# One subtraction per weight block instead of two: DVE's low parts in a two-layer fp32 decoder kernel

## The chip, the core and the metric

The kernel runs on one core of a Trainium2 chip. The metric is device time in microseconds (us) from one launch to its end; the time of a kernel is the median of its runs. The engines are named as in the profile: PE is TensorE's matmul and PEld its weight load, DVE is VectorE, ACT is ScalarE, POOL is GpSimd, SP is the engine that issues the weight loads.

## What is computed

Two decoder layers work on 288 tokens (256 of a prompt and 8 sequences of 4), all in fp32. Layer 0 mixes tokens with a retention and a short convolution, layer 1 with a gated linear recurrence (HGRN2); after each mixer comes a PEER block, a mixture over 16384 tiny experts:

```python
hn  = rmsnorm(x) * (1 + scale) + shift
x   = x + gate1 * mixer(hn @ w_in) @ w_out
hn  = rmsnorm(x) * (1 + scale2) + shift2
q   = hn @ wq                       # product keys, top 16 of 128, twice, then top 16 of 256
act = gelu(u[eid] . hn)             # eid: the 16 chosen experts of each head
x   = x + gate2 * sum(softmax(vals) * act * v[eid])
```

The kernel computes the expert products densely: all of `u @ hn`, then a gate that is zero except at the chosen experts, then all of `gate @ v`.

## The kernel before, in words

**Weight blocks.** Every large weight matrix is cut into blocks of 128 partitions x 1024 fp32 (8 square pieces of 128x128). There are 620 blocks that go through the split described next: `ab_in` 28, `ab_out` 8, `wq` 16, `u` 128 and `v` 128 for layer 0, `hg_in` 32, `hg_out` 8, `wq`, `u` and `v` again for layer 1. A further 96 blocks of conditioning weights are multiplied as they are. SP loads each block (512 KB) into one of four slots of `raw` (line 327), waiting until the low part of the block four places earlier has been made.

**The split.** A product is made as three products of fp32r values. ACT copies the block to its high part, in two halves of 512 columns (`high_half`, line 425, semaphore `high_ready`). DVE subtracts the high part from the raw block and so makes the low part, also in two halves (`low`, lines 658 to 664, semaphore `low_ready`, one count per half). `spl` holds two blocks, each with its high and low part. ACT may write a half of the high part of block n when PE has ended the same half of block n-2 (`half_done`, line 423).

**The products.** For each of the 8 pieces PE runs three matmuls of 288 columns (lines 1187 to 1189): high weights with high input, high with low, low with high. The pieces come in the order k = 0 to 7. Before k = 0 PE waits until the first half's low part is there, before k = 4 until the second half's is (lines 1202 to 1203 in `linear`, 1426 to 1427 for `v`):

```python
if k % 4 == 0:
    pe.wait_ge(low_ready, i * 8 + (2 * (SPLIT[name] + s) + k // 4 + 1))
```

**Order on ACT while PE makes `u`, `wq`, `ab_in` and `hg_in`** (`read_out`, lines 437 to 448). When PE has ended block n-2, ACT reads that block's result out of PSUM (line 520 with Gelu for `u`, line 487 for the others), then copies the second half of block n, then the first half of block n+1. The steps are unrolled by four in a hardware loop. Where the function of the loop's first read-out asks for it, the engine executes a table load (ACT_TABLE_LOAD) in front of it, once in each round of the loop. During `u`, between the read-outs of blocks 95 and 96, ACT also takes an Exp for the gates (line 523).

**Order on DVE.** During the first part of `u`, DVE ranks the keys (`topk`, lines 953 to 1053) and makes low parts in between, at places written out by hand (`feed`, which calls `split_low`). Afterwards, and in the other products, it makes the low parts alone (`only_split`). During `v` it alternates a block's low part with the low part of the gates of one expert (`weight_low`, line 1126), which PE also waits for. The first block of `ab_in` and of `ab_out` are made outside these loops (lines 689 and 1154).

Of the kernel before, what the change touches and what calls it, by code (L numbers as in the profile page):

```python
# [24 lines left out]
F32 = mybir.dt.float32  # L25
F32R = mybir.dt.float32r
U32 = mybir.dt.uint32
ALU = mybir.AluOpType
# [30 lines left out]
HALF = D_MODEL // 2  # L59
# [44 lines left out]
def trunk(nc, t):  # L104

    with ExitStack() as ctx:
        def sb(name, shape, dt=F32):
            return ctx.enter_context(nc.sbuf_tensor(name, shape, dt))

        def sem(name):  # L110
            return ctx.enter_context(nc.semaphore(name))
# [3 lines left out]
        raw = sb("raw", [P, RING, D_MODEL])  # L115
        spl = sb("spl", [P, 2, 2, D_MODEL], F32R)
# [130 lines left out]
        high_ready, low_ready, half_done = sem("high_ready"), sem("low_ready"), sem("half_done")  # L247
# [390 lines left out]
        def _(dve):  # L638
# [18 lines left out]

            def low(number, slot):

                for part in range(2):  # L660
                    dve.wait_ge(high_ready, number * 2 + (part + 1))
                    cols = slice(HALF * part, HALF * part + HALF)
                    dve.tensor_tensor(spl[:, slot % 2, 1, cols], raw[:, slot, cols],  # L663
                                      spl[:, slot % 2, 0, cols].bitcast(F32), ALU.subtract).then_inc(low_ready, 1)

            def split_low(name, i, s):

                if (nxt := after(name, i, s)) is not None:
                    low(nxt[0], (s + 1) % 4)
# [13 lines left out]
            def norm(j, k):  # L683

                part = 24 * (j % 2)
                if j == 0:
                    mean_root(j)
                    dve.wait_ge(ada_read, 2 * 4)
                    low(0, 0)
                gain = norm_g[:, j, :, None].broadcast_to([P, KC, NS])  # L690
                link(dve.tensor_scalar(amp[:], mod[:, part + 8:part + 16, :], 1.0, None, ALU.add))
                link(dve.tensor_tensor(amp[:], amp[:], gain, ALU.mult))
                if j > 0:
                    mean_root(j)
                by_seq = h[:, :, T_PROMPT:T].rearrange("p k (s j) -> p k s j", j=L_SEQ)
                for c in range(PAIRS):
                    pair = slice(2 * c, 2 * c + 2)
                    link(dve.tensor_tensor(h[:, pair, :], x[:, pair, :], rstd[:, None, :].broadcast_to([P, 2, T]), ALU.mult))
                    for n in (2 * c, 2 * c + 1):
                        dve.tensor_scalar(h[:, n, 0:T_PROMPT], h[:, n, 0:T_PROMPT], amp[:, n, 0:1], mod[:, part + n, 0:1],  # L700
                                          ALU.mult, ALU.add)
                        ins = dve.tensor_tensor(by_seq[:, n], by_seq[:, n], amp[:, n, 1:9, None].broadcast_to([P, N_SEQ, L_SEQ]), ALU.mult)
                    link(ins)
                    for n in (2 * c, 2 * c + 1):
                        ins = dve.tensor_tensor(by_seq[:, n], by_seq[:, n], mod[:, part + n, 1:9, None].broadcast_to([P, N_SEQ, L_SEQ]), ALU.add)
                    ins.then_inc(h_ready, 1)
                    if c > 0:
                        low_input(k, c - 1)
                low_input(k, PAIRS - 1)
# [399 lines left out]
            def peer(l):  # L1109
# [12 lines left out]
                if l == 0:  # L1122
                    low(SPLIT["v0"], 0)
# [440 lines left out]
```

## Time and profile before

| | us |
|---|---|
| runs: median of 3 (lowest to highest) | 2834.19 (2831.55 to 2838.06) |
| the profiled execution's own time | 2838.84 |
| its span, from the first to the last instruction | 2837.3 |
| PE busy | 2561.5 |
| DVE busy | 1794.1 |
| ACT busy | 1349.4 |
| POOL busy | 183.9 |

The span is one profiled execution; 1.5 us lie around it. Times in a timeline count from the span's start. "Granted clock" is the share of TensorE's full clock that the chip allowed in a stretch. In a timeline row stand start, duration, engine, line, operation, output and inputs, and the count of merged instructions; in brackets, the idle time of the engine just before the instruction and what ended it. Matmuls overlap: each lasts some 0.29 us and one starts every 0.13 us.

### The profile page before, as it was taken

The page shows a single profiled execution, that of the slowest core. Times are in us where ns is not written, and L with a number is a line of the kernel's source. Part 1 is how long each engine was busy: PE and PEld are TensorE (multiplying, and loading weights), DVE is VectorE, ACT ScalarE, POOL GpSimd, SP SyncE. Part 2 cuts the span into 40 slices and gives each one's busy share as a digit, 9 for nine tenths or more (in the row PEclk, how much of TensorE's full clock was granted, in tenths as well). Part 3 has the DMA queues.
Part 4 walks back from the last instruction along what each step waited for, and adds up shares of the span by engine and source line. Part 5 has one row for each costly group of instructions (what it writes and reads, how often), then busy time and mean ns, then how long its engine had stood idle before and what let it go on. Part 6 is the DMA issues. An engine that isn't in the chain of part 4 may idle for free.

```text
span 2837.3 us, 55687 instructions
## 1 busy us (share of the span) xinstructions
PE 2561.5 (90%) x17972; PEld 2407.4 (85%) x17972; DVE 1794.1 (63%) x4076; ACT 1349.4 (48%) x2491; POOL 183.9 (6%) x201
## 2 busy tenths in 40 slices
PE   6996899999987899999797968999999767999996
PEld 3963899999965699999796858999999756999996
DVE  2436569884479755555546875588844798555554
ACT  2512345555556545545454223455556544555553
POOL 1000000000034200000000000000000243000000
PEclk7976899999999999999898878999999978999998
DMA  6544444545544355455342104445454200555542
GB/s 239 165 168 169 135 135 159 166 148 164 162 154 155 135 183 167 163 164 168 122 163 75 59 37 143 140 157 163 148 169 157 81 0 20 182 163 167 166 163 83
DMA packets 108412, 401.05 MB, mean 141 GB/s; under 512 B 12384, under 2 KB 12528, under 8 KB 107200
## 3 DMA queue, kind: packets, MB, share of 16 engines
q1 hardware_dynamic: 103104, 375.44, 40.3%
q0 software_dynamic: 5248, 24.88, 2.4%
q8 instruction: 29, 0.48, 0.1%
q14 instruction: 31, 0.25, 0.0%
HBM read 389.62 MB, written 10.65 MB: 141 GB/s over the span
## 4 chain that ended last, share of the span: by engine, by line
PE 80%; DVE 13%; issue 3%; DMA 2%; ACT 1%; DVEq 1%; SPq 0%; POOL 0%; ACTq 0%; POOLq 0%
PE ps L1187 22%; PE ps L1189 22%; PE ps L1188 22%; PE ps L1413 4%; DVE onehot L1093 3%; DMA raw<-in_ada_w 2%; PE ps L1216 2%; DVE spl L663 1%; PE ps L1333 1%; DVE big L1099 1%; PE ps L1349 1%; PE ps L1362 1%; PE ps L1252 1%; DVE big L1044 1%; DVE big L1039 1%
## 5 line engine op out<-in xcount | busy, mean ns | idle before, releaser
L1187 PE MATMUL ps<-hs,spl 128*128 128x288 f32 x4960 | 1482.5, 299 | 76.0 <-DVE hs L715 45.9
L1188 PE MATMUL ps<-hs,spl 128*128 128x288 f32 x4960 | 1473.7, 297 | 0.0
L1189 PE MATMUL ps<-hs,spl 128*128 128x288 f32 x4960 | 1471.2, 297 | 0.0
L663 DVE TENSOR_TENSOR spl<-raw,spl 128x512 fp32r<-128x512 f32 x1240 | 843.1, 690 | 833.7 <-ACT spl L425 831.3
L425 ACT ACTIVATE spl<-raw 128x512 fp32r<-128x512 f32 x1240 | 772.9, 630 | 631.6 <-PE ps L1189 631.1
L1187 PEld LDWEIGHTS ps<-hs,spl 128*128 128x128 f32 x4960 | 940.8, 190 | 89.5 <-issue 58.2
L1189 PEld LDWEIGHTS ps<-hs,spl 128*128 128x128 f32 x4960 | 943.7, 190 | 0.0
L1188 PEld LDWEIGHTS ps<-hs,spl 128*128 128x128 f32 x4960 | 942.4, 190 | 0.0
L1413 PE MATMUL ps<-hs,onehot 128*128 128x128 f32 x1152 | 209.4, 329 | 94.0 <-DVE onehot L1093 70.0
L1413 PEld LDWEIGHTS ps<-hs,onehot 128*128 128x128 f32 x1152 | 172.7, 224 | 134.8 <-issue 57.7
L1093 DVE TENSOR_SCALAR onehot<-iota,choice 128x128 f32<-128x128 f32 x576 | 240.8, 481 | 5.5 <-PEq L1402 4.4
L370 POOL TENSOR_TENSOR hs<-iota,choice 128x512 fp32r<-128x512 f32 x144 | 153.9, 1069 | 1174.9 <-ACT big L520 1002.8
L520 ACT ACTIVATE big<-ps 128x288 f32 (+1 forms) x256 | 105.4, 412 | 178.1 <-PE ps L1189 177.5
L534 ACT ACTIVATE hs<-hs 128x512 fp32r<-128x512 f32 x144 | 90.7, 630 | 86.6 <-PE ps L1413 77.6
L1126 DVE TENSOR_TENSOR hs<-big,hs 128x288 fp32r<-128x288 f32 x256 | 115.6, 452 | 0.6 <-ACT hs L544 0.6
L544 ACT ACTIVATE hs<-big 128x288 fp32r (+1 forms) x256 | 109.6, 428 | 4.6 <-DVEq L1107 4.6
L520 ACT ACT_TABLE_LOAD x62 | 79.5, 1283 | 63.2 <-PE ps L1189 63.1
L1099 DVE TENSOR_TENSOR big<-big,ps 128x512 f32 x144 | 97.6, 678 | 13.8 <-PE ps L1413 12.5
L1216 PE MATMUL ps<-raw,cs 128*32 128x512 f32 x384 | 74.2, 723 | 28.2 <-DMA raw<-in_ada_w 19.3
L531 ACT ACTIVATE hs<-hs 128x512 fp32r<-128x512 f32 x144 | 88.8, 617 | 3.2 <-POOL hs L370 3.1
L487 ACT ACTIVATE big<-ps 128x288 f32 (+1 forms) x92 | 37.9, 412 | 95.9 <-PE ps L1189 95.8
L1216 PEld LDWEIGHTS ps<-raw,cs 128*32 128x32 f32 x384 | 12.6, 121 | 69.3 <-DMA raw<-in_ada_w 36.2
(223 smaller groups left out, 1287.7 us busy)
## 6 DMA issues: line engine op xcount, KB each, us to landing
raw<-in_peer_u SPq DMA_DIRECT2D x256, 512.0 KB, 3.4
raw<-in_peer_v SPq DMA_DIRECT2D x256, 512.0 KB, 3.3
raw<-in_ada_w SPq DMA_DIRECT2D x96, 512.0 KB, 4.8
raw<-in_peer_wq SPq DMA_DIRECT2D x32, 512.0 KB, 3.3
raw<-in_hg_w_in SPq DMA_DIRECT2D x32, 512.0 KB, 3.4
raw<-in_ab_w_in SPq DMA_DIRECT2D x28, 512.0 KB, 3.4
raw<-in_ab_w_out SPq DMA_DIRECT2D x8, 512.0 KB, 5.3
big<-in_state_hgrn POOLq DMA_DIRECT2D x8, 512.0 KB, 3.9
```

Of the source, the lines that this page charges most:

```text
L370: pool.tensor_tensor(apart[:, g % 2], iota[:, None, :].broadcast_to([P, 4, P]), choice[:, 1, bass.ds(i * TOKENS + 4 * g, 4)][:, :, None].b ...
L425: act.activation(spl[:, slot % 2, 0, cols], raw[:, slot, cols], ACT.Copy).then_inc(high_ready, 1)
L520: act.activation(gates[:, bass.ds(i * 4 + s, 1), :], ps[:, s % 2:s % 2 + 1, 0:T], ACT.Gelu).then_inc(gelu_ready, 1)
L663: dve.tensor_tensor(spl[:, slot % 2, 1, cols], raw[:, slot, cols], spl[:, slot % 2, 0, cols].bitcast(F32), ALU.subtract).then_inc(low_read ...
L1093: dve.tensor_scalar(onehot[:, (4 * g + j) % 8, :], iota[:], choice[:, 0, bass.ds(tok, 1)], choice[:, 2, bass.ds(tok, 1)], ALU.is_equal, AL ...
L1099: dve.tensor_tensor(w, w, ps[:, 6 + g % 2, :].rearrange("p (j e) -> p e j", j=4), ALU.mult).then_inc(gate_free, 1)
L1126: dve.tensor_tensor(hs[:, 1, slot, :], gates[:, bass.ds(e, 1), :].rearrange("p a t -> p (a t)"), hs[:, 0, slot, :].bitcast(F32), ALU.subtr ...
L1187: pe.matmul(out, spl[:, slot, 0, cols], high, start=start, stop=False, skip_group_check=True)
L1188: pe.matmul(out, spl[:, slot, 0, cols], low, start=False, stop=False, skip_group_check=True)
L1189: return pe.matmul(out, spl[:, slot, 1, cols], high, start=False, stop=stop, skip_group_check=True)
L1216: ins = pe.matmul(ps[lo:lo + GROUP, b, :], cs[:, NS * k:NS * k + GROUP], raw[:, k // 2, ROWS * (k % 2):ROWS * (k % 2) + ROWS], start=k < 4 ...
L1413: pe.matmul(ps[:, 6 + g % 2, j * P:j * P + P], onehot[:, (4 * g + j) % 8, :], seconds[:, g % 2, j, :].bitcast(F32), start=True, stop=True) ...
```

## The change

The two subtractions of 128x512 become one of 128x1024. It waits for both halves of the high part and then counts `low_ready` up by two at once; nothing else differs, so every count that another engine waits for is reached as before, but both halves' counts come together.

```diff
             def low(number, slot):
 
-                for part in range(2):
-                    dve.wait_ge(high_ready, number * 2 + (part + 1))
-                    cols = slice(HALF * part, HALF * part + HALF)
-                    dve.tensor_tensor(spl[:, slot % 2, 1, cols], raw[:, slot, cols],
-                                      spl[:, slot % 2, 0, cols].bitcast(F32), ALU.subtract).then_inc(low_ready, 1)
+                dve.wait_ge(high_ready, number * 2 + 2)
+                dve.tensor_tensor(spl[:, slot % 2, 1, :], raw[:, slot, :], spl[:, slot % 2, 0, :].bitcast(F32), ALU.subtract).then_inc(low_ready, 2)
```

## Rows read from the trace of the kernel before

**Rows 1.** The chain that ended last, from the page: shares of the span.

```profile
PE 80%; DVE 13%; issue 3%; DMA 2%; ACT 1%; DVEq 1%; SPq 0%; POOL 0%; ACTq 0%; POOLq 0%
```

**Rows 2.** Stretches: length, busy time (count) of PE, PEld, DVE, ACT, POOL; clock, DMA.

```profile
152.00:265.00 113.00, 87.33 (x378) 48.06 (x378) 54.36 (x88) 15.28 (x42) 2.94 (x5) 0.68 0.44 160
560.00:660.00 100.00, 95.70 (x701) 93.34 (x700) 72.62 (x168) 54.07 (x95) 0.00 (x0) 1.00 0.47 155
660.00:800.00 140.00, 139.58 (x1049) 139.34 (x1047) 59.77 (x98) 79.67 (x140) 0.00 (x0) 1.00 0.50 161
975.00:1389.00 414.00, 407.15 (x3061) 406.92 (x3061) 228.72 (x406) 205.08 (x384) 4.26 (x8) 0.99 0.52 169
```

**Rows 3.** DVE's subtraction, from the page: busy us, mean ns, idle before it.

```profile
L663 DVE TENSOR_TENSOR spl<-raw,spl 128x512 fp32r<-128x512 f32 x1240 | 843.1, 690 | 833.7 <-ACT spl L425 831.3
```

**Rows 4.** Timeline of ACT in layer 0's u: a table load, then two blocks' copies.

```profile
661.46 1.28 ACT L520 ACT_TABLE_LOAD   x1 [1.05 <-PE ps L1189]
663.07 1.15 ACT L425 ACTIVATE spl<-raw 128x512 fp32r<-128x512 f32 x2
664.68 0.41 ACT L520 ACTIVATE big<-ps 128x288 f32 x1 [0.47 <-PE ps L1189]
```

**Rows 5.** Timeline of DVE over the same blocks.

```profile
663.72 1.29 DVE L663 TENSOR_TENSOR spl<-raw,spl 128x512 fp32r<-128x512 f32 x2 [2.59 <-ACT spl L425]
...
672.04 0.69 DVE L663 TENSOR_TENSOR spl<-raw,spl 128x512 fp32r<-128x512 f32 x1 [1.31 <-ACT spl L425]
```

**Rows 6.** Timeline of PE there: one block's last matmul, the next block's first.

```profile
664.24 0.29 PE L1189 MATMUL ps<-hs,spl 128*128 128x288 f32 x1
664.38 0.30 PE L1187 MATMUL ps<-hs,spl 128*128 128x288 f32 x1
```

**Rows 7.** DVE's groups by shape: two-input operations of other lengths.

```profile
L715 DVE TENSOR_TENSOR hs<-big,hs 128x576 fp32r<-128x576 f32 x24 | 17.9, 753 | 0.5
...
L903 DVE TENSOR_TENSOR big<-big 32x1024 f32<-32x1024 f32 x8 | 9.7, 1212 | 2.7 <-ACT big L604 1.8 <-DVE big L924 0.9
```

**Rows 8.** Groups of ACT's lines in 379:800 (layer 0's u), then in 1400:1510 (hg_in).

```profile
L520 ACT ACT_TABLE_LOAD x31 | 39.8, 1283 | 31.6 <-PE ps L1189 31.6
...
L487 ACT ACT_TABLE_LOAD x5 | 6.4, 1283 | 5.1 <-PE ps L1189 5.1
```

**Rows 9.** Timeline of DVE behind the Exp of line 523, and in hg_in.

```profile
702.85 2.03 DVE L663 TENSOR_TENSOR spl<-raw,spl 128x512 fp32r<-128x512 f32 x3 [3.31 <-ACT spl L425]
...
1428.62 1.29 DVE L663 TENSOR_TENSOR spl<-raw,spl 128x512 fp32r<-128x512 f32 x2 [2.60 <-ACT spl L425]
```

**Rows 10.** Who waited for whom: in total us, times, longest us.

```profile
PEld ps L1187 <- DVE spl L663: 18.7, 32, 1.3
```

**Rows 11.** Timeline of DVE and of PE late in the key ranking.

```profile
604.66 1.28 DVE L663 TENSOR_TENSOR spl<-raw,spl 128x512 fp32r<-128x512 f32 x2
605.86 0.75 DVE L1018 MAX8 rstd<-big 128x8 f32<-128x256 f32 x2
...
605.40 0.40 PE L1187 MATMUL ps<-hs,spl 128*128 128x288 f32 x1 [1.01 <-DVE spl L663]
```

**Rows 12.** Timelines of ACT, DVE and PE at the first blocks of ab_in and ab_out.

```profile
48.20 1.16 ACT L425 ACTIVATE spl<-raw 128x512 fp32r<-128x512 f32 x2
...
48.98 1.29 DVE L663 TENSOR_TENSOR spl<-raw,spl 128x512 fp32r<-128x512 f32 x2 [24.68 <-ACT spl L425]
...
267.57 2.44 ACT L425 ACTIVATE spl<-raw 128x512 fp32r<-128x512 f32 x4
...
269.07 0.58 PE L1187 MATMUL ps<-hs,spl 128*128 128x288 f32 x1 [2.30 <-DVE spl L663]
```

**Rows 13.** Timelines of ACT and DVE in v.

```profile
1003.38 0.63 ACT L425 ACTIVATE spl<-raw 128x512 fp32r<-128x512 f32 x1 [0.95 <-PE ps L1189]
...
1004.65 0.45 DVE L1126 TENSOR_TENSOR hs<-big,hs 128x288 fp32r<-128x288 f32 x1
```

**Rows 14.** Loads of u, from the page: KB each, median us from issue to landing.

```profile
raw<-in_peer_u SPq DMA_DIRECT2D x256, 512.0 KB, 3.4
```

## The prediction

> **What bounds the kernel now.** I began with the chain of waits that ended last: 80% of the span is PE, 13% DVE [rows 1]. The table by stretches then says where PE has idle time to give. In the second part of layer 0's u (660 to 800) PE is busy 139.58 of 140 us and in v (975 to 1389) 407.15 of 414, both at a granted clock of 0.99 or 1.00 [rows 2]: there every delay of a block's first matmul is paid in full. In 660 to 800 PE starts 1049 matmuls, one per 133.5 ns, so a block of 24 takes 3.20 us. DVE has room on average: the 1240 subtractions take 843.1 us and DVE stood idle 833.7 us ahead of them, nearly all of it waiting for ACT's copy [rows 3]. So shorter DVE work buys nothing in most blocks. What counts is when a block's first half may start on PE. Today it may start as soon as the first 512 columns have a low part; with the change it needs all 1024.
>
> **How late the whole block is.** I followed one block in three timelines. ACT waits for a result, loads a table for 1.28 us, reads out, and copies the second half of one block and the first of the next in one go [rows 4]. DVE takes that second half at 663.72 [rows 5]. PE starts this block at 664.38, right behind the last matmul of the block before at 664.24 [rows 6]: PE had no slack, and its first half had been ready for long; the second half's low part, ready at 663.72 + 0.69 = 664.41, is not needed until 12 matmuls later. This block I call late: its second copy is late because of the table load. An ordinary block's second half starts on DVE at 672.04 [rows 5]; it is the block that PE starts at 664.38 + 3 x 3.20 = 673.98, so a whole-block subtraction of 1.22 us would end at 673.26, 0.7 us early: hidden by PE's work on the block before.
>
> **The price of one operation of 1024.** The trace of before has none with these operands. Two inputs and 512 columns take 690 ns [rows 3]; 576 columns take 753, and 1024 columns on 32 partitions 1212 [rows 7]. From 512 to 576 the slope is 0.98 ns a column, from 576 to 1024 it is 1.02; 690 + 512 x 1.03 = 1.22 us. That is my value; bounds are 1.21 [rows 7] and 2 x 0.69 = 1.38, as if nothing were saved. Two halves back to back take 1.29 from start to end [rows 5], so the merged one saves 0.07 us of DVE, not 0.16: neighbours overlap. The Trainium skill's page "VectorE: DVE Perf Modes", section "The DRAIN you can't avoid", says that the next operation does not issue until the pipe has emptied; by that two halves would take 1.38 and the saving would be 0.16, and the sum below would be about 3 us smaller. The trace disagrees (1.29 for two).
>
> **The sum, part by part.**
>
> *Late blocks in u.* DVE now starts at the same 663.72, since it has waited for the second copy either way, and ends at 664.94. PE starts 0.05 us behind DVE's end (first half of 604.66 + 0.69 = 605.35, matmul at 605.40 [rows 11]), so at 664.99 instead of 664.38: 0.61 to 0.62 us later. There is one table load per four blocks, 31 in a layer's u [rows 8]. Five lie in or just behind the stretches that DVE bounds (below); one follows the Exp and is later still: DVE starts at 702.85 [rows 9], PE's start is 664.38 + 12 x 3.20 = 702.78, new start 702.85 + 1.22 + 0.05 = 704.12, so 1.34. A layer: 25 x 0.62 + 1.34 = 16.8 us; two layers: 33.7. PE does not regain it, and the read-outs and copies behind it shift along, so the next round pays again.
>
> *Stretches bound by DVE.* PE waited for DVE's low part 32 times, 18.7 us by the weight loads [rows 10]: 16 blocks in each layer's u, during the key ranking, in two stretches of 6 and 10 blocks. There the pair takes 1.20 us of DVE before its next operation starts, and PE stands idle 1.01 us and starts 0.05 behind the *first* half [rows 11]. Now PE waits for the whole: 1.22 instead of 0.69 behind the operation's start, 0.53 once per stretch (the next blocks wait for DVE anyway), and DVE gains 0.07 per block. Per layer 2 x 0.53 - 16 x 0.07 = -0.1; I take 0, between -1.1 (no entry cost) and +1.1 (no gain).
>
> *hg_in.* Its loads of tables number five [rows 8]; three stand ahead of a block of the same pattern (DVE idle 2.60 us, then a pair, at 1428.62 [rows 9], and again 12.8 and 25.6 us later). One lies in the product's first round, one at an end where DVE is ready earlier; both cost nothing. 3 x 0.62 = 1.9.
>
> *First blocks.* ab_in: the two copies start at 48.20 and take 1.16, so the second ends at 49.36; DVE starts there with its usual 0.03 lag (49.39) instead of 48.98 and ends at 50.61 instead of 50.27 [rows 12]. The norm stands behind it on DVE: +0.34. ab_out: the second copy ends at 267.57 + 1.16 = 268.73; DVE 268.76 to 269.98; PE 270.03 instead of 269.07 [rows 12]: +0.96.
>
> *v, wq, the rest.* What ACT starts on a block's end begins 0.30 us behind the next block's first matmul (664.68 and 664.38 [rows 4, 6]). In v such a copy starts at 1003.38, so that matmul lies near 1003.1, and the block that the copy serves starts one block later, near 1006.3; DVE's gate part, the last thing that block waits for, ends at 1005.10 [rows 13]. Moved by 0.53 it still ends 0.6 us early: nothing, as long as no table load stands there. SP frees a raw slot 0.53 later at most; a slot's turn is four blocks, 12.8 us, against 3.4 us to land [rows 14]: nothing. POOL is not touched. 620 fewer waits and instructions lie on a DVE with idle time: nothing.
>
> Sum: 33.7 + 0 + 1.9 + 0.3 + 1.0 = **+36.9 us**. The profiled execution took 2838.84 us, 4.65 above the median; the sum makes it 2875.7, and the median 2834.19 + 36.9 = **2871.1 us**, 1.3% slower.
>
> **Rivals.**
>
> *The late blocks are covered after all; no change.* If something that the rows don't show held those blocks' first matmuls anyway, what is left is 1.3 for the first blocks and at best -2.2 in the stretches: about 2833 to 2835. For it: DVE's wait shows as idle time that costs nothing. Against it: PE has no idle time at 664.38, and 139.58 of 140 us are busy.
>
> *The operation is much shorter; faster.* In the DVE-bound stretches 18.7 us could be won at most. At 0.69 for 1024 columns the late blocks would cost 55 x 0.09 = 5 us and the stretches would give up to 18.7: about 2821. It decides below some 0.8 us (55 x 0.20 = 11 against 32 x 0.49 = 16). Against it stands the row of 1024 columns at 1.21 [rows 7].
>
> *PE's clock falls; much slower.* With the change such a delay of 0.62 us comes in every 13.4. Between 152 and 265 PE was idle 25.7 of 113 us and the granted clock averaged 0.68, a mix of its levels of 1.2 and 2.4 GHz; between 560 and 660 it was idle 4.3 of 100 us, in gaps like the 1.01 at 605.40, and kept 1.00, so 2.4 GHz [rows 2, 11]. If every late block were followed by one block at 1.2 GHz, 55 x 3.2 = 176 us more: about 3047. It would decide from the first such drop on. The Trainium skill's page "TensorE: Matmul & The Clock Gate", Part 1, tells of the lower clock as the state after idleness, which would send the time that way; the stretch 560 to 660 disagrees for gaps this short.
>
> **How the numbers follow.** A measurement of this kernel can tell about 0.2% (5.7 us) from no change. Forecast 0.88, falling clock 0.05, covered 0.05, short operation 0.02; so slower by more than that 0.93, within it 0.05, faster 0.02. Range: with 1.38 us the 55 late blocks cost 0.16 more each and 32 blocks of the stretches 0.09, in all 12 more (2883); with a cover 0.2 us larger than the rows show, 11 less (2860). I take 2860 to 2884.
>
> **What would show it.** In the profile after: L663 620 times at about 1220 ns; in u, one PE gap per four blocks, ended by DVE's L663, with some 0.46 us of idle time (0.62 less the 0.16 by which a matmul of 0.29 outlasts the step of 0.13); the times PEld waits for L663 up from 32 to some 85; PE busy in 140 us of late u down from 139.6 to some 134; v without new gaps; granted clock still 1.00 in u. I am wrong if PE shows no such gap behind table loads, if v shows gaps, or if the subtraction is far from 1.22.

## The result, and the profile after

The changed kernel takes 2884.36 us (median of 4 runs, 2879.79 to 2886.88), the kernel before 2832.87 in the same comparison (4 runs). The ratio is **1.0177**, with a 95% interval of 1.0157 to 1.0197: slower by some 50 us where 36.9 were forecast. The profiled execution of the changed kernel has a span of 2885.3 us, 48.0 more than before.

The page of the changed kernel, its groups by line. The subtraction is now line 661 and the three matmuls are lines 1184 to 1186:

```profile
L661 DVE TENSOR_TENSOR spl<-raw,spl 128x1024 fp32r<-128x1024 f32 x620 | 759.2, 1225 | 965.9 <-ACT spl L425 961.2
L520 ACT ACT_TABLE_LOAD x62 | 79.5, 1283 | 63.1 <-PE ps L1186 63.1
```

620 operations of 1225 ns stand where 1240 of 690 stood [rows 3]: DVE is busy with them for 759.2 us instead of 843.1. The table loads are the same 62, 31 in a layer's u [rows 8]. The 84 us that DVE saved bought nothing; it waits that much longer, and more, for ACT (961.2 us of idle time against 831.3).

Who waited for whom, in total us, times, longest us:

```profile
PEld ps L1184 <- DVE spl L661: 63.9, 86, 1.5
```

PE's weight loads now wait 86 times where they waited 32 times [rows 10]. The forecast was some 85. Stretches of the changed kernel, columns as in [rows 2]: 140 us of late u in layer 0, v of layer 0, and the HGRN2 stage of layer 1 between hg_in and hg_out.

```profile
683.00:823.00 140.00, 134.35 (x992) 132.00 (x990) 51.64 (x54) 74.55 (x132) 0.00 (x0) 1.00 0.47 153
994.70:1403.00 408.30, 408.27 (x3070) 408.30 (x3071) 203.36 (x255) 202.65 (x380) 0.58 (x1) 1.00 0.51 167
1535.77:1717.47 181.70, 143.00 (x883) 117.81 (x882) 141.56 (x431) 52.30 (x98) 7.99 (x15) 0.78 0.13 46
```

PE is idle 5.65 us in 140 us of late u where it was idle 0.42 in a like stretch [rows 2], at a granted clock of 1.00; in v nothing is lost. Here is one late block, the same one as in [rows 4 to 6], from the timelines of ACT, DVE and PE of the changed kernel:

```profile
676.09 1.28 ACT L520 ACT_TABLE_LOAD   x1 [1.05 <-PE ps L1186]
677.39 0.41 ACT L520 ACTIVATE big<-ps 128x288 f32 x1
677.70 1.14 ACT L425 ACTIVATE spl<-raw 128x512 fp32r<-128x512 f32 x2
...
678.42 1.23 DVE L661 TENSOR_TENSOR spl<-raw,spl 128x1024 fp32r<-128x1024 f32 x1 [3.25 <-ACT spl L425]
...
679.70 0.40 PE L1184 MATMUL ps<-hs,spl 128*128 128x288 f32 x1 [0.54 <-DVE spl L661]
679.94 0.29 PE L1185 MATMUL ps<-hs,spl 128*128 128x288 f32 x1
680.07 0.30 PE L1186 MATMUL ps<-hs,spl 128*128 128x288 f32 x1
```

Read it from the top: table load, read-out, second copy (677.70 + 0.62 = 678.32), and only then the subtraction, all 1.23 us of it. PE stands idle 0.54 us and is released by line 661. Two details matter for the size. DVE starts 0.10 us behind the end of ACT's copy; before it was 663.72 against 663.07 + 0.62 = 663.69, so 0.03. And the second matmul behind the gap starts 0.24 us after the first, where the usual step is 0.13.

Where the 48.0 us lie, from the starts of the 620 blocks' first matmuls in the two traces:

| stretch | changed minus before, us |
|---|---|
| up to u of layer 0 | +0.5 |
| u of layer 0 | +22.9 |
| gates and v of layer 0 | -1.6 |
| norm and hg_in | +1.7 |
| HGRN2 stage between hg_in and hg_out | +2.3 |
| hg_out to wq of layer 1 | -0.2 |
| u of layer 1 | +22.4 |
| gates, v and the end | +0.1 |

Inside layer 0's u: 25 late blocks at 0.80 us each (0.70 in the start, 0.10 in the second matmul) are 20.0, the block behind the Exp is 1.5, one more block of the key ranking 0.2, and the two stretches bound by DVE 1.05 and 0.11. Layer 1's u repeats all of these but one block of the first stretch, which comes to 0.7 there. The three late blocks of hg_in cost 0.80 us each as well.

### The profile page after: what moved, and what is told of

It reads as the page before. It is cut to its first block and busy times, and to the rows that moved or that the text cites. A ratio compares the mean times of both kernels' runs of the same rounds, so it can differ in the third digit from the quotient of the medians.

```text
span 2885.3 us, 55220 instructions
## 1 busy us (share of the span) xinstructions
PE 2576.2 (89%) x17972; PEld 2409.2 (83%) x17972; DVE 1718.1 (60%) x3456; ACT 1348.8 (47%) x2491; POOL 183.8 (6%) x201
## 5 line engine op out<-in xcount | busy, mean ns | idle before, releaser
L661 DVE TENSOR_TENSOR spl<-raw,spl 128x1024 fp32r<-128x1024 f32 x620 | 759.2, 1225 | 965.9 <-ACT spl L425 961.2
```

The lines of the kernel that those rows point to most:

```text
L661: dve.tensor_tensor(spl[:, slot % 2, 1, :], raw[:, slot, :], spl[:, slot % 2, 0, :].bitcast(F32), ALU.subtract).then_inc(low_ready, 2)
```

## Experiments

The theory: a block is late when a table load stands ahead of ACT's second copy, because the merged subtraction can do no part of its work before that copy ends. The rivals were that PE's coarser wait costs by itself, that every merged block pays a little, that the longer operation has a cost of its own, and that PE's clock falls.

### A count of one instead of two

```diff
                 dve.wait_ge(high_ready, number * 2 + 2)
-                dve.tensor_tensor(...).then_inc(low_ready, 2)
+                dve.tensor_tensor(...).then_inc(low_ready, 1)
...
-                            sp.wait_ge(low_ready, i * 8 + 2 * (SPLIT[name] + s - 3))
+                            sp.wait_ge(low_ready, i * 4 + (SPLIT[name] + s - 3))
...
-                        if k % 4 == 0:
-                            pe.wait_ge(low_ready, i * 8 + (2 * (SPLIT[name] + s) + k // 4 + 1))
+                        if k == 0:
+                            pe.wait_ge(low_ready, i * 4 + (SPLIT[name] + s + 1))
```

(`...` stands for what is left out: the operands, and SP's wait at a product's first blocks and PE's in `v`, which change in the same way.)

> The changed kernel, but the merged subtraction counts low_ready up by one per block instead of two, and PE and SP wait for blocks instead of halves. My theory: the count of two is what put the wait for ACT into an instruction of its own (in the changed kernel a wait stands alone ahead of the subtraction and the subtraction starts 0.10 us behind ACT's second copy, where it was 0.03 before). With a count of one the wait is part of the subtraction again, the lag is 0.03, each of the 55 late blocks starts PE 0.07 us sooner: 3.9 us, and the stretches that DVE bounds give some 1 to 2 us more; 4 to 6 us less than the changed kernel, so about 45 us above the kernel before (ratio 1.015 to 1.017). Rival: the longer lag belongs to the operation of 1024 columns; then the lag stays at 0.10 and the time is that of the changed kernel (1.018).

Measured: 2878.76 us (2875.70 to 2887.43, 5 runs), ratio 1.0174 (1.0156 to 1.0192). The times alone cannot tell it from the changed kernel; the trace can. The timelines of ACT, DVE and PE at the same late block:

```profile
676.44 1.14 ACT L425 ACTIVATE spl<-raw 128x512 fp32r<-128x512 f32 x2
...
677.09 1.23 DVE L661 TENSOR_TENSOR spl<-raw,spl 128x1024 fp32r<-128x1024 f32 x1 [3.25 <-ACT spl L425]
...
678.37 0.40 PE L1184 MATMUL ps<-hs,spl 128*128 128x288 f32 x1 [0.47 <-DVE spl L661]
```

The copy ends at 677.06, DVE starts at 677.09: the lag is 0.03 again, with the same operation of 1.23 us. PE's idle time falls from 0.54 to 0.47 us, and u loses 19.8 us a layer instead of 22.9 and 22.4. The instructions of DVE's sequencer at the line of the wait (count; shortest, median and longest ns; first and last start in us) say why: in the changed kernel, here, and in the kernel before:

```profile
L660 DVEq EVENT_SEMAPHORE  x620: 21/21/2265, 46.4 to 2851.0; - x155
...
L660 DVEq EVENT_SEMAPHORE  x52: 21/21/50, 48.1 to 2088.3; - x52
...
L661 DVEq EVENT_SEMAPHORE  x52: 21/21/50, 48.9 to 2052.2; - x52
```

With the count of two a wait of its own stands ahead of each of the 620 subtractions; with a count of one only 52 such waits are left, as many as in the kernel before, and the list shows none for the others, so their wait is part of the subtraction. The 0.07 us per late block belong to the count of two, then, not to the merging.

### Halves on DVE, but PE waits for the whole block

```diff
-                        if k % 4 == 0:
-                            pe.wait_ge(low_ready, i * 8 + (2 * (SPLIT[name] + s) + k // 4 + 1))
+                        if k == 0:
+                            pe.wait_ge(low_ready, i * 8 + (2 * (SPLIT[name] + s) + 2))
```

(and the same in `v`.)

> The kernel before with its two halves on DVE, but PE waits ahead of each block's first matmul until both halves are there. My theory: what the merged operation costs is that all its work starts only behind ACT's second copy; that PE waits for the whole block is by itself cheap, since the first half is subtracted early. A late block's second half ends at 664.41 in the trace of before, its matmul could start at 664.46 instead of 664.38: 0.09 later, and 0.10 more because a matmul after a gap is followed 0.24 instead of 0.13 us later; 55 x 0.19 = 10 us, and some 0.6 us at each of four stretches bound by DVE: 10 to 14 us slower than before (ratio 1.0035 to 1.005). Rival: the coarser wait of PE is the cost, whoever makes the low part; then it is as slow as the changed kernel (1.016 to 1.019).

Measured: 2850.81 us (4 runs), ratio 1.0074 (1.0057 to 1.0090): some 21 us, more than the 10 to 14 expected and less than half of the change's loss. Timelines of DVE and PE at the same block:

```profile
666.03 1.29 DVE L663 TENSOR_TENSOR spl<-raw,spl 128x512 fp32r<-128x512 f32 x2 [2.59 <-ACT spl L425]
...
666.55 0.29 PE L1189 MATMUL ps<-hs,spl 128*128 128x288 f32 x1
666.78 0.40 PE L1187 MATMUL ps<-hs,spl 128*128 128x288 f32 x1
667.02 0.30 PE L1188 MATMUL ps<-hs,spl 128*128 128x288 f32 x1
```

The block starts 0.23 instead of 0.13 behind the last matmul, so 0.09 to 0.10 late, and pays 0.10 for the restart, as worked out. In the trace u loses 6.8 and 6.7 us a layer, and the HGRN2 stage takes 184.8 us instead of 179.4; the expectation had only the first part. These make 18.9 us, but the other stages of this one execution are together 7.0 us shorter than in the trace of before, so its span is only 11.9 us longer; how the 21 us of the medians divide is not shown. The coarser wait is not free, then, but at a late block it costs 0.2 us against 0.8, and in both layers' u 13.5 us against 45.3: most of the loss there comes from DVE starting its work late, not from PE waiting for all of it.

### Merged everywhere but in u and hg_in

```diff
-            def low(number, slot):
+            def low(number, slot, whole=False):
+                if whole:
+                    dve.wait_ge(high_ready, number * 2 + 2)
+                    dve.tensor_tensor(spl[:, slot % 2, 1, :], raw[:, slot, :], spl[:, slot % 2, 0, :].bitcast(F32), ALU.subtract).then_inc(low_ready, 2)
+                    return
...
-                    low(nxt[0], (s + 1) % 4)
+                    low(nxt[0], (s + 1) % 4, name not in ("u0", "u1", "hg_in"))
```

(`...` stands for lines left out: the loop over the two halves, behind the `return`, and what follows it are as before.)

> The merged subtraction in all products but u of both layers and hg_in (so in v, wq, ab_in, ab_out, hg_out: 332 of 620 blocks), halves in those three and for the first blocks that stand outside the loops. My theory: only blocks behind a table load of ACT pay, and those lie in u and hg_in; so the time is that of the kernel before within 3 us (ratio 0.999 to 1.001). Rival: every merged block pays a little; then 332 / 620 of the loss, some 27 us (ratio 1.009).

Measured: 2827.87 us (12 runs), ratio 0.9989 (0.9980 to 0.9998). The page's groups show both forms at work:

```profile
L662 DVE TENSOR_TENSOR spl<-raw,spl 128x1024 fp32r<-128x1024 f32 x330 | 404.4, 1225 | 523.7 <-ACT spl L425 522.4
L667 DVE TENSOR_TENSOR spl<-raw,spl 128x512 fp32r<-128x512 f32 x580 | 388.2, 687 | 365.2 <-ACT spl L425 363.6
```

330 merged blocks cost nothing that can be measured: the loss is in u and hg_in. That it is 3 us faster than before is below what a measurement of this kernel can tell from no change. Its trace is shorter by 3.7 us in layer 1's gates, where nothing is merged, and by 2.8 in the v behind them. That v is 2.8 us shorter in the kernel with halves and PE waiting for the whole block too, and 1.4 in a second trace of the kernel before; so the merging is not shown to be its cause.

### No table load in u: halves and merged

```diff
-                    act.activation(gates[...], ps[:, s % 2:s % 2 + 1, 0:T], ACT.Gelu).then_inc(gelu_ready, 1)
+                    act.activation(gates[...], ps[:, s % 2:s % 2 + 1, 0:T], ACT.Copy).then_inc(gelu_ready, 1)
```

With halves:

> The kernel before, but ACT reads the results of u out with a plain copy instead of Gelu (Gelu is left out), so no table load stands in u's loop any more. My theory: in the kernel before the loads were hidden, PE being the bound; the time falls by little, 0 to 10 us, by way of the stretches where DVE is behind (ratio 0.9965 to 1.0).

Measured: 2833.07 us (10 runs), ratio 0.9997 (0.9987 to 1.0008). 62 table loads of 1.28 us less on ACT change nothing while DVE works in halves: they were hidden. Merged:

> The changed kernel with the same plain copy in place of Gelu. My theory: the late blocks of u are late through the table loads alone; without them the merged subtraction costs only hg_in's three late blocks (2.4 us), the first blocks (1 us) and what the stretches bound by DVE give or take (2 us either way): within -2 to +6 us of the same kernel with halves, e4 (ratio to before 0.996 to 1.002), and no PE gap per four blocks in the late part of u. Rival: the loss comes from the operation's length or from PE's clock, not from the table loads; then this kernel stays 40 us or more above e4.

Measured: 2844.39 us (4 runs), ratio 1.0046 (1.0032 to 1.0061). Three quarters of the loss are gone with the table loads, and the rival (40 us or more) has fallen. 140 us of late u in this kernel:

```profile
651.00:791.00 140.00, 140.00 (x1053) 139.93 (x1052) 54.25 (x53) 69.69 (x134) 0.00 (x0) 1.00 0.51 162
```

PE is busy all the time: no gap is left there. But 11 us by the medians, 14 by the ratios, lie between this kernel and its twin with halves, above the 6 I had allowed. The two traces differ by 8.5 us in all: 2.5 and 2.2 us in u (all in the stretches bound by DVE), 2.5 in hg_in (whose table loads stay), 3.1 in the HGRN2 stage (184.8 against 181.7), and -1.8 in the rest. The first is a term of the prediction that I took as zero. So a merged block costs something without a table load too, where DVE is behind; the HGRN2 stage's part, and what the medians show beyond the traces, are not explained.

### ACT copies before it reads out

```diff
-                    act.wait_ge(half_done, i * 8 + 2 * (SPLIT[name] + s + 1))
-                    reader(i, s)
                     split_high(name, i, s, ahead=2, parts=(1,))
+                    act.wait_ge(half_done, i * 8 + 2 * (SPLIT[name] + s + 1))
+                    reader(i, s)
```

With halves on DVE:

> The kernel before, but ACT copies the second half of block n before it reads out the result of block n-2 (and so before the table load), in all products with a read-out. My theory: the read-out has slack (it ends some 2.6 us behind the end of a block that PE replaces after 3.3), so nothing gets worse; DVE waits a little less in the key ranking: -8 to +1 us (ratio 0.997 to 1.0005).

Measured: 2840.38 us (12 runs), ratio 1.0026 (1.0015 to 1.0036): slower by 0.3%, against the expectation. Merged, with a count of one:

> The merged subtraction with a count of one (as in e1), and ACT copies the second half of block n before the read-out and its table load. My theory: the second copy is no longer behind the table load, so there are no late blocks in u and hg_in; the merged subtraction then only shortens DVE's work, by some 0.07 us per block, which counts in the stretches bound by DVE: -10 to +2 us against the kernel before (ratio 0.9965 to 1.001), at or below e6. Rival: PE's wait for whole blocks costs whatever ACT's order is; then some 40 us slower than before, as e1.

Measured: 2842.61 us (10 runs), ratio 1.0032 (1.0021 to 1.0044). The 50 us are gone down to 9, and merged and halves are now alike; but neither beats the kernel before. The page and the waits of the merged one, then its timeline of ACT at the Exp:

```profile
L425 ACT ACT_TABLE_LOAD x68 | 87.2, 1283 | 3.2 <-PE ps L1186 2.0
L520 ACT ACT_TABLE_LOAD x62 | 79.5, 1283 | 1.1
...
PEld ps L1184 <- DVE spl L661: 21.8, 36, 1.7
```

```profile
692.19 1.28 ACT L523 ACT_TABLE_LOAD   x1
693.48 0.45 ACT L523 ACTIVATE rstd<-rstd 128x288 f32<-128x288 f32 x1
693.95 1.28 ACT L425 ACT_TABLE_LOAD   x1
695.24 0.63 ACT L425 ACTIVATE spl<-raw 128x512 fp32r<-128x512 f32 x1
```

The late blocks are gone (36 waits instead of 86). The new order put a second table load into every round, ahead of the copy, 68 in all; it is hidden, except behind the Exp, where the copy now stands behind two loads and PE's next block starts 1.6 us late, in both kernels and both layers. In the stretches bound by DVE the merged kernel stays 1.2 us a layer behind its twin with halves. The HGRN2 stage takes 188.0 us in both, 8.5 more than before; but the two profiled executions as a whole differ from that of before by only -1.3 us (halves) and +4.2 us (merged), so how the 7 to 9 us of the medians divide is not shown.

### The same two kernels once more

> The kernel before once more, unchanged, for a second trace. The HGRN2 stage between hg_in and hg_out has no subtraction of this change in it, yet its length differs between the traces so far: 179.4 us before, 181.7 with the change, 184.8 and 188.0 in others, with a granted clock of 0.79, 0.78, 0.76 and 0.75. If that is an accident of the single execution, this trace may show another of these lengths for the same kernel, and the 2.3 us that the changed kernel lost there do not belong to the change. If a kernel always has the same length there, this trace shows 179.4 again.

> The changed kernel once more, unchanged, for a second trace. My theory: u loses the same 22 to 23 us a layer in every execution, 0.80 us at every late block; the HGRN2 stage may come out at another length than 181.7. Rival: that stage's 181.7 belongs to the changed kernel and comes again.

Measured: 2836.92 and 2886.16 us, one execution each. The HGRN2 stage in the two second traces, the kernel before first:

```profile
1513.01:1692.44 179.43, 139.81 (x884) 115.77 (x882) 141.48 (x431) 52.26 (x98) 8.02 (x15) 0.79 0.13 47
```

```profile
1534.81:1716.52 181.71, 143.03 (x883) 117.85 (x882) 141.61 (x431) 52.28 (x98) 8.02 (x15) 0.78 0.13 46
```

Other kernels had other lengths there; with halves and PE waiting for the whole block, then with halves and ACT copying first:

```profile
1517.54:1702.36 184.82, 145.59 (x883) 119.76 (x882) 141.70 (x431) 52.33 (x98) 7.99 (x15) 0.76 0.13 45
...
1507.86:1695.83 187.97, 148.67 (x884) 121.64 (x882) 141.89 (x431) 52.46 (x98) 7.99 (x15) 0.75 0.13 45
```

Both lengths of the two kernels came again, to 0.01 us, and u of the changed kernel lost 22.9 and 22.5 us again. The stage's 2.3 us are no accident of one execution, then. That every execution of a kernel has its length is not shown: 28 executions of the kernel before, of which no stage is on record, lie between 2824.97 us (granted clock 0.940) and 2838.90 (0.934), and its two traces, at 2838.84 and 2836.92, would be among the longer ones.

## Why the prediction was right, and where it was short

- **Which blocks pay: right.** Late blocks behind table loads in u and hg_in, nothing in v, wq and the rest. Shown by the block by block traces, by the merged products outside u and hg_in (0.9989), and by taking the loads away (1.0177 falls to 1.0046).
- **The operation's length: right.** 1225 ns for 1.22 us forecast; the bounds of 1.21 and 1.38 were wider than needed. The Trainium skill's page "VectorE: DVE Perf Modes" gives, in its section on the TRN2 errata, (N + 151) / 0.96 ns for an fp32 addition of two tensors, measured there at 512 and 2048 columns; the estimate from it for 1024 columns is 1224, and this trace's subtraction agrees with 1225.
- **The price of a late block: short by a quarter.** 0.62 us was forecast, 0.80 measured. Two terms were missing. I carried over the lag of 0.03 us from copy to subtraction; it became 0.10, because counting by two moved the wait into an instruction of its own (shown by the count of one). The prediction had put the waits at nothing, as 620 fewer of them. And I took PE to run on at its usual step after the gap; the second matmul comes 0.10 us late. That second term could have been read before: the matmul behind a gap in [rows 11] lasts 0.40 us instead of 0.29. For 55 blocks the two make 55 x 0.18 = 9.9 us, most of the 11.1 by which the trace exceeds the forecast (48.0 against 36.9).
- **The stretches bound by DVE: taken as 0, measured +1.2 us in layer 0** (+1.05 and +0.11), just above the upper bound of +1.1 that the prediction named, and +0.8 in layer 1. The entry cost was there; the gain of 0.07 us a block was mostly used up by the separate wait: in the changed kernel the delay falls by only 0.01 us at most blocks inside a stretch, with the count of one by 0.07. With the count of one the two stretches come to +0.28 and -0.28 us, as the prediction's -0.1 has it.
- **The HGRN2 stage: not forecast.** +2.3 us in a stage without any split; its cause is open.
- **First blocks: about right.** ab_out's first matmul stands at 270.03, the very figure worked out, but that is chance: what lies ahead of it differs by up to 3 us between executions, and the second trace of the changed kernel has it at 267.91. Counted from the start of ACT's two copies it came 2.65 us behind instead of 1.50, so 1.15 late where 0.96 was forecast; in ab_in the norm came 2.94 instead of 2.50 behind them, 0.44 late where 0.34 was forecast.
- **The rest.** Smaller shifts in v of layer 0, wq of layer 1 and hg_out (-1.2, -1.1 and +0.8 us), where the prediction had nothing, are not explained.
- **The rivals.** The granted clock of late u stayed at 1.00 with a gap every 13.6 us: the falling clock did not come there. The covered late blocks and the short operation are refuted by the gap and by 1225 ns.

The mechanism held; the step that failed is the term "0.61 to 0.62 us later" of a late block, which measured 0.80. The measured 2884.36 us stands at the very top of the range of 2860 to 2884, a third of a microsecond beyond it. That end was worked out from an operation of 1.38 us, which did not come; that the terms left out came to about as much is luck.

## What to carry to other kernels

An operation that is split in two may be split not for its own speed but so that its first half can run while the second half's input is still being made; merging it moves all of its time behind the last input, and what that costs is read at the blocks where the last input comes latest, not at the average block. A DVE with a third of its time idle says nothing about this. When a merge must be paid for, count the gap's restart on the waiting engine, and look in the trace whether a larger semaphore step has moved the wait into an instruction of its own, as it did here.

## What the runs showed of the hardware that I had not expected

- Of 620 subtractions that count their semaphore by one, all but 52 carry their own wait; counting by two, all 620 have the wait in front of them as a separate instruction, and they start 0.07 us later (0.10 against 0.03 us behind the copy).
- After each gap at a block's start in u, from 0.1 us to 1.6, the second matmul starts some 0.24 us after the first (0.21 to 0.24), not 0.13: a stop costs 0.10 us on top of its length.
- The HGRN2 stage, whose instructions no experiment touched, took 179.4, 181.7, 184.8 or 188.0 us, with granted clocks of 0.79, 0.76 to 0.78, 0.76 and 0.75: a mix of the two levels, 1.2 and 2.4 GHz. PE is busy 139.8 of the 179.4 us in the kernel before. Each of the two kernels that were profiled twice showed its own length again. What selects the length was not tried; the differences are as large as what the small changes here were expected to do.
